# Key norms of the prefix pairs: from a full-width scaling of the keys to row factors per token

### Which function is being tuned?

```python
def l2norm(x, eps=1e-6):
    return x * lax.rsqrt(jnp.sum(x * x, axis=-1, keepdims=True) + eps)

# q,k (B,T,H,Dk), v (B,T,H,Dv), g/beta (B,T,H), s0 (B,H,Dk,Dv).
# S_t = exp(g_t) (I - beta_t k_t k_t^T) S_{t-1} + beta_t k_t v_t^T,  o_t = S_t^T q_t.
```

### Which lines change?

The keys stay unnormed. The squares are now the weights and a matrix of two columns (ones on one half of the partitions each) moves against them, so that the sums come out with tokens on partitions, 8 columns in all; the root and the reciprocal are taken of those. With N the inverse norms of the keys on the diagonal, the products k k^T are those of raw keys with N on both sides; the system is solved in a form scaled by N on one side, so that only row factors are needed: `KN` is N, `KNB` beta N, `KNNB` beta N N. `KNB` scales the values, `KNNB` the products k k^T, and `BW` is made from `KNNB`. The turn of the keys waits for the root (`nr`) and no longer for the scaled keys (`n2`). A scratch area for transfers is declared smaller.

```diff
-EGC, EGE, ETOT, BETA, DT, G8, BW, DTE = 0, 8, 16, 24, 28, 32, 40, 44
-TS_COLS = 48
+EGC, EGE, ETOT, BETA, DT, G8, BW, DTE, KN, KNB, KNNB = 0, 8, 16, 24, 28, 32, 40, 44, 48, 52, 56
+TS_COLS = 60
...
-        bones = sb(pair_stack, "bones", [P, P])
+        halves_of = sb(pair_stack, "halves_of", [P, 2])
...
         def pe_head(eng, g):
...
-            for j in range(2):
-                last = eng.matmul(banks[:, 5, j * 256:j * 256 + 256], bones[:], k_sq[:, j, :], start=True, stop=True)
+            for c in range(2):
+                for j in range(2):
+                    last = eng.matmul(banks[:, 5, 4 * c + 2 * j:4 * c + 2 * j + 2], k_sq[:, j, chunk_cols(c)], halves_of[:],
+                                      start=True, stop=True)
             last.then_inc(ms["bu"], 1)
...
         def pe_pair(eng, g):
...
-            q.need("n2")
-            eng.wait_ge(tok_exp, g + 1)
+            q.need("nr")
             for c in range(2):
                 pe_turn(eng, 3 + 2 * c, 0, [in_p[:, K_IN + j, chunk_cols(c)] for j in range(4)]).then_inc(ms["turn"], 1)
...
         def act_norms(eng, g):
...
-            eng.activation(k_sq[:].rearrange("p a b -> p (a b)"), banks[:, 5, :], ACT.Sqrt, bias=eps[:]).then_inc(ms["nr"], 1)
+            eng.activation(tsc[:, g % 2, 0:2, KN:KN + 4], v3(banks[:, 5, 0:8], 2), ACT.Sqrt, bias=eps[:]).then_inc(ms["nr"], 1)
...
         def dve_head(eng, g):
             tt, q = eng.tensor_tensor, Pair(eng, g)
             eng.wait_ge(tok_exp, g + 1)
             ts = tsc[:, g % 2, 0:2]
-            tt(ts[:, :, BW:BW + 4], ts[:, :, BETA:BETA + 4], ts[:, :, EGC + 4:EGC + 8], ALU.mult)
             tt(ts[:, :, DTE:DTE + 4], ts[:, :, DT:DT + 4], ts[:, :, EGE:EGE + 4], ALU.mult)
             q.need("nr")
-            eng.reciprocal(k_sq[:], k_sq[:])
-            eng.drain()
-            keys = in_p[:, K_IN:K_IN + 2, :]
-            tt(keys, keys, k_sq[:], ALU.mult).then_inc(ms["n2"], 1)
+            eng.reciprocal(ts[:, :, KN:KN + 4], ts[:, :, KN:KN + 4])
+            eng.drain()
+            tt(ts[:, :, KNB:KNB + 4], ts[:, :, BETA:BETA + 4], ts[:, :, KN:KN + 4], ALU.mult)
+            eng.drain()
+            tt(ts[:, :, KNNB:KNNB + 4], ts[:, :, KNB:KNB + 4], ts[:, :, KN:KN + 4], ALU.mult)
+            eng.drain()
+            tt(ts[:, :, BW:BW + 4], ts[:, :, KNNB:KNNB + 4], ts[:, :, EGC + 4:EGC + 8], ALU.mult)
+            eng.drain()
...
-                for name, o, col in (("kd", EGE + 4, 0), ("wk", BW, 0), ("tv", BETA, 256)):
+                for name, o, col in (("kd", EGE + 4, 0), ("wk", BW, 0), ("tv", KNB, 256)):
...
-                    stt(at, banks[:, 3 + 2 * c + h % 2, h // 2 * P:h // 2 * P + P], q.ts[c][:, BETA + h:BETA + h + 1], at,
+                    stt(at, banks[:, 3 + 2 * c + h % 2, h // 2 * P:h // 2 * P + P], q.ts[c][:, KNNB + h:KNNB + h + 1], at,
...
-    nc = bacc.Bacc("TRN2", target_bir_lowering=False, num_devices=CORES)
+    nc = bacc.Bacc("TRN2", target_bir_lowering=False, num_devices=CORES, dynamic_dma_scratch_size=8192)
```

More of the change, by code:

```diff
@@ L1357, in program @@
         per_pair = dict(
-            tqk=1, bu=1, nr=1, n2=1, lg=2, dec_g=2, dec_x=2, turn=2, scaled=2, kq=4, s0=2, st_t=4, sts=2, xl=24, sx=12,
+            tqk=1, bu=1, nr=1, lg=2, dec_g=2, dec_x=2, turn=2, scaled=2, kq=4, s0=2, st_t=4, sts=2, xl=24, sx=12,
             yl=24, sy=12, uw=2, uws=2, ws=2, delta=2, gst=2, gates=4, th=4, la=1, lm=1, lsq=1, ch=2, xw=2,
@@ L3050, in _ @@
             dve.memset(raw12[:], 0.0)
-            dve.memset(bones[:], 0.0)
+            dve.memset(halves_of[:], 0.0)
             dve.drain()
-            for r in (LOW, HIGH):
-                dve.memset(bones[r, r], 1.0)
+            for h, r in enumerate((LOW, HIGH)):
+                dve.memset(halves_of[r, h:h + 1], 1.0)
             for state in prompt_state.values():
```

### What does the profiler show before the change?

The page is one execution under the profiler, slowest core; times in us unless marked ns, Lnnn a source line. Parts: engine busy times, 40 slices in busy tenths (PEclk is TensorE's granted clock), DMA queues, the critical chain, the costliest instruction groups (busy, mean ns, idle before and its releaser), DMA issues.

```text
span 1506.9 us, 28066 instructions; the slowest of 8 cores (1485.1 to 1506.9 us)
## 1 busy us (share of the span) xinstructions
PE 1190.3 (79%) x10827; PEld 1031.5 (68%) x10827; DVE 932.2 (62%) x2050; ACT 578.1 (38%) x986; POOL 252.4 (17%) x694
## 2 busy tenths in 40 slices
PE   4756588679897798978888867677676888999994
PEld 3634477458685586766878756566676858999994
DVE  5657376466674666755858548585742636666655
ACT  4431552242513515236154154435232535444342
POOL 3610205003132023230310402223110000000000
PEclk8878799889998899997979878787876989999997
DMA  6682332614135142333512250211136404555552
GB/s 182 191 256 94 122 120 99 209 43 157 67 108 158 73 135 71 118 100 138 170 51 100 73 148 16 75 50 49 51 100 197 154 15 126 163 174 170 167 168 88
DMA packets 82214, 178.77 MB, mean 119 GB/s; under 512 B 12144, under 2 KB 42256, under 8 KB 81696
## 3 DMA queue, kind: packets, MB, share of 16 engines
q1 hardware_dynamic: 81440, 176.41, 37.5%
q10 hardware_dynamic: 640, 0.56, 0.1%
HBM read 145.37 MB, written 31.57 MB: 117 GB/s over the span
## 4 chain that ended last, share of the span: by engine, by line
PE 38%; DVE 24%; DMA 11%; ACT 11%; DVEq 8%; issue 4%; ACTq 2%; POOL 0%; POOLq 0%; SPq 0%
DMA raw_sb<-w 7%; PE banks L437 6%; PE banks L1696 6%; PE banks L438 6%; PE banks L439 5%; DVE wlo_sb L1012 5%; ACT whi_sb L843 4%; DVE uc_sb L1105 3%; PE banks L1421 2%; DMA ldb_sb<-x_t 2%; DVE k_sq_sb L2686 2%; PE banks L1848 2%; DVE rstd_sb L1158 1%; DVEq L1087 1%; PE banks L1798 1%
## 5 line engine op out<-in xcount | busy, mean ns | idle before, releaser
L437 PE MATMUL banks<-hh_sb,whi_sb 128*128 128x272 f32 (+3 forms) x1136 | 406.3, 358 | 75.4 <-DVE wlo_sb L1012 30.8
L438 PE MATMUL banks<-hh_sb,wlo_sb 128*128 128x272 f32 (+3 forms) x1136 | 378.3, 333 | 0.0
L439 PE MATMUL banks<-hl_sb,whi_sb 128*128 128x272 f32 (+3 forms) x1136 | 377.2, 332 | 0.0
L437 PEld LDWEIGHTS banks<-hh_sb,whi_sb 128*128 128x128 f32 x1136 | 233.8, 206 | 105.4 <-issue 39.7
L439 PEld LDWEIGHTS banks<-hl_sb,whi_sb 128*128 128x128 f32 x1136 | 233.7, 206 | 14.0
L1012 DVE TENSOR_TENSOR wlo_sb<-raw_sb,whi_sb 128x1024 fp32r<-128x1024 f32 x136 | 168.6, 1241 | 120.1 <-ACT whi_sb L843 119.3
L438 PEld LDWEIGHTS banks<-hh_sb,wlo_sb 128*128 128x128 f32 x1136 | 234.8, 207 | 9.8
L843 ACT ACTIVATE whi_sb<-raw_sb 128x1024 fp32r<-128x1024 f32 x136 | 142.7, 1051 | 96.4 <-DMA raw_sb<-w 81.8
L1105 DVE SCALAR_TENSOR_TENSOR uc_sb<-ust_sb,par_sb,uc_sb 128x512 f32<-128x512 f32 (+1 forms) x120 | 83.4, 695 | 21.0 <-ACT uc_sb L906 13.2
L920 ACT ACTIVATE uc_sb<-uc_sb 128x512 f32<-128x512 f32 (+2 forms) x44 | 23.6, 537 | 189.2 <-DVE uc_sb L1105 159.6
L437 PE MATMUL banks<-g_hi_sb,whi_sb 128*128 128x272 f32 x176 | 53.4, 303 | 9.6 <-DVE x_sb L1214 5.5
(11 more groups left out here) (492 smaller groups left out, 2411.3 us busy)
## 6 DMA issues: line engine op xcount, KB each, us to landing
raw_sb<-w SPq DMA_DIRECT2D x136, 512.0 KB, 3.7
whi_sb<-kept_dram SPq DMA_DIRECT2D x42, 512.0 KB, 5.1
wlo_sb<-kept_dram SPq DMA_DIRECT2D x42, 512.0 KB, 6.2
uc_dram<-uc_sb SPq DMA_DIRECT2D x36, 256.0 KB, 2.3
in_p_sb<-uc_dram SPq DMA_DIRECT2D x14, 512.0 KB, 5.6
kept_dram<-whi_sb SPq DMA_DIRECT2D x12, 512.0 KB, 5.6
kept_dram<-wlo_sb SPq DMA_DIRECT2D x12, 512.0 KB, 6.6
ldb_sb<-x_t SPq DMA_DIRECT2D x24, 256.0 KB, 4.4
```

What stands on the lines that cost most here:

```text
L437: eng.matmul(out, xh, yh, start=first, stop=False)
L438: eng.matmul(out, xl, yh, start=False, stop=False)
L439: return eng.matmul(out, xh, yl, start=False, stop=last)
```

### How long did it take before?

| what | before |
|---|---|
| time, median of 3 runs | 1512.43 us |
| span of the profiled execution (core 7, the slowest) | 1506.9 us |
| spans of the 8 cores | 1485.1 to 1506.9 us |
| mean granted clock of TensorE, core 7 | 0.876 of full speed |
| TensorE matmuls busy | 1190.3 us (79%) |
| VectorE busy | 932.2 us (62%) |
| ScalarE busy | 578.1 us (38%) |
| the seven pairs' heads, first and last reciprocal start | 177.1 us, 774.7 us |

### What was expected?

TensorE's waits through the key norms' reciprocal in seven prefix pairs were taken as the bound. Four late pairs 16 us plus three early 13 us made 29; four fifths, put at 24 us, gave 1488 us, range 1477 to 1502.

### What happened to the run time?

The edit saved 1.7% of the run time.

The changed kernel is faster: against the kernel before, run beside it, its time has the ratio 0.9834, with a 95% interval of 0.9801 to 0.9868. Of 1512.4 us that is 1487.3 us, about 25 us less. (The plain median of all its four runs, 1496.59 us, is not used: two of the four had one die at a lower clock, and the comparison leaves such runs out.)

A forecast was written before the change was run, and what follows sets the result against it.

The forecast's parts named there:

- The mechanism: In the seven prefix pairs, TensorE's waits run through the key norms' reciprocal; the change lets the turn go after an 8-column root.
- All seven reciprocals lie on the path: In the seven prefix pairs, the chain of waits runs through the key norms' reciprocal, seven times 3.35 us, about 2%.
- The small vector operations run beside the turn: In the prefix pairs, VectorE's remaining small operations after the root were to run while TensorE turns the keys.
- Two products of the sums become eight, and cost TensorE 1.05 us a pair: Key sums on TensorE: eight products with 128x128 weights take about 1.8 us in place of 0.73, 1.05 us more.
- In the four late pairs the turn comes 3.9 us sooner, 16 us in all: Pairs starting after the one before ended: decay product ends at 306.75, just behind the root; turn 3.9 us sooner, 16 us.
- In the three early pairs VectorE's hold goes, and the decay product runs at the full clock, 13 us in all: Pairs whose head lies inside the pair before: no 3.44 us idle before the decay product, 4.3 us each, 13 us.
- The clock's share: Decay product in the three early pairs: 1.9 us gained a pair, from 3.78 us at the lower clock to 1.88.
- The added products: Extra key-sum products on TensorE in the three early pairs: 1.05 us a pair taken off the gain.
- Weight splits and loads take a fifth back: Weights' splits and loads, also in the chain of waits, take back some of 29 us; four fifths, 24 us, counted on.

### Why was the prediction right, and where its steps missed?

The main cause of the gain is the wait for VectorE's full-width reciprocal (3.35 us) and product (0.69 us) of the key norms, which stood on the path in all seven prefix pairs. With both put back behind the root and waited for, in the four pairs that start late, the part with the pairs got 17.8 us longer; in the three that begin early, 11.6 us; the change had made it 26.3 us shorter. The same work in the four late pairs, in a hole where VectorE was idle, cost nothing, and the smaller scratch area alone gave a ratio of 1.0009.

The forecast was 1488 us, in a range of 1477 to 1502 us. The measured ratio, 0.9834, puts the kernel at 1487.3 us. The mechanism was right. That the number came within 1 us is partly luck: an added cost that was put too high made up for waits and clock losses that the sum didn't have. Step by step:

- *All seven reciprocals lie on the path.* Right. In the chain of waits before the change, followed in order of time on core 7, all seven stand, from 177.12 to 774.79 us. The changed kernel's chain has none among its costliest lines, and each pair reached its first product k k^T 3.5 to 5.7 us sooner (mean of eight cores).
- *The small vector operations run beside the turn.* Right: they take 0.95 us (303.21 to 304.16 in the second pair) and end before the turn starts at 305.80.
- *Two products of the sums become eight, and cost TensorE 1.05 us a pair.* Wrong. They become four, each recorded as two passes. At the full clock the narrow sums run from 369.60 to the next product at 370.50, 0.90 us, where the wide ones took 0.76 us (376.60 to 377.36): 0.14 us more. At the lower clock, in the second pair of core 7, the narrow form took 1.71 us, and the wide one, put back into the changed kernel, 1.49 us. With it the kernel's ratio stayed at 0.983.
- *In the four late pairs the turn comes 3.9 us sooner, 16 us in all.* The sum was near, 17.7 us, but it is made of other terms. The turn itself came 3.1 us sooner (mean of four pairs and eight cores). It now starts when the decay product ends, and that was taken to end at 306.75 us by one window of one core, in which TensorE's clock was high again early. There it started 4.3 us behind the squares; the means over the cores, before the change, are 4.4, 5.8, 6.8 and 5.5 us, and it often runs at the low clock. What the step left out is the gain behind the turn, 1.35 us: without the idle time the clock doesn't fall a second time. That these two made up for each other is luck.

The second pair of core 7 shows both. Windows from the first matmul behind the pass's norms, first before the change, then after (the clock is the number ahead of the last two: 0.50 is the lower level, 1.2 GHz, 1.00 the upper, 2.4 GHz, and what lies between is a mean of both):

```profile
core 7: us, PE busy (x) PEld busy (x) DVE busy (x) ACT busy (x) POOL busy (x), PEclk, DMA share, GB/s
298.00:301.40 3.40, 3.39 (x12) 2.82 (x12) 0.88 (x3) 2.52 (x7) 0.00 (x0) 0.54 0.00 0
301.40:303.80 2.40, 2.40 (x13) 2.05 (x13) 0.00 (x0) 2.32 (x5) 0.71 (x3) 1.00 0.00 0
303.80:305.70 1.90, 1.89 (x5) 0.57 (x3) 0.24 (x2) 1.80 (x5) 0.00 (x0) 1.00 0.00 0
305.70:310.60 4.90, 0.00 (x0) 0.00 (x0) 4.04 (x2) 3.09 (x5) 0.00 (x0) 0.73 0.00 0
310.60:315.20 4.60, 4.55 (x15) 3.74 (x16) 2.08 (x6) 0.78 (x2) 0.00 (x0) 0.55 0.00 0
```

```profile
core 7: us, PE busy (x) PEld busy (x) DVE busy (x) ACT busy (x) POOL busy (x), PEclk, DMA share, GB/s
295.10:298.90 3.80, 3.75 (x12) 3.22 (x12) 0.93 (x3) 2.88 (x8) 0.00 (x0) 0.50 0.69 272
298.90:303.40 4.50, 4.50 (x16) 3.92 (x16) 0.35 (x2) 4.29 (x11) 0.71 (x3) 0.50 0.00 0
303.40:305.80 2.40, 2.40 (x5) 1.00 (x4) 0.52 (x4) 1.68 (x2) 0.00 (x0) 0.71 0.00 0
305.80:308.30 2.50, 2.50 (x16) 2.01 (x14) 1.86 (x6) 1.10 (x3) 0.00 (x0) 1.00 0.00 0
```

Before, the clock is up at 301.4, falls in the 4.9 us without a matmul, and the turn and what follows run at 0.55. After, it stays at 0.50 until past 303.4, which delays the decay product, and from the turn on it is 1.00. The turn comes 2.0 us sooner against the start of the squares, the first product k k^T 4.0 us.

- *In the three early pairs VectorE's hold goes, and the decay product runs at the full clock, 13 us in all.* The hold was right, and 13.4 us were measured, but the terms are others, and they made up for each other. The idle time went as said: the decay product starts 3.4, 3.4 and 2.9 us sooner behind the squares (means of eight cores). The clock's share, put at 1.9 us a pair from one core, was seen on core 7 in the third pair (1.98 us in place of 3.78), but over the cores it is 1.7, 1.1 and 0.8 us. The added products, put at 1.05 us, cost hardly anything. In their place the third pair has a new wait: on all eight cores TensorE now idles 1.1 us ahead of the first product k k^T, until ScalarE has made the decays' exponentials, where before it didn't idle. In the fifth pair three cores idled there before, 1.1 us each, and all eight do after, 1.4 us each.
- *Weight splits and loads take a fifth back.* Four fifths of the 29 us would be 23 us and not the 24 that were taken, which is 1 us of the forecast. The size was about right (31.1 us gained at the first products k k^T, 26.3 left at the end of the pairs, 24.7 in the mean span), but most of what could be traced lies elsewhere. Of the 4.8 us, 1.7 are lost in the third pair, 1.7 in the sixth and 0.9 in the seventh (means of eight cores). In the third pair part of it is the clock. On core 7, over the same 98 matmul records, before and then after:

```profile
395.44:405.00 9.56, 7.28 (x98) 5.77 (x98) 5.38 (x16) 3.99 (x9) 0.00 (x0) 1.00 0.02 8
```

```profile
383.41:394.50 11.09, 8.89 (x98) 6.88 (x98) 5.42 (x16) 6.05 (x12) 0.00 (x0) 0.85 0.17 64
```

The columns are those of the windows above: 9.56 us at 1.00 became 11.09 us at 0.85, 1.5 us given back, since the granted clock fell there. That is core 7. Before the change the clock fell in this stretch on three of the eight cores too, after it on six, so in the mean the stretch explains about 0.5 of the 1.7 us. Where the rest is lost stays open; most of it comes over 45 us later, and weight splits and loads aren't ruled out there.

In the stretch TensorE idles 2.2 to 2.3 us, while VectorE makes the factors of the levels, in every trace, whether the clock falls or not. The new wait of 1.1 us just ahead of it goes with more falls. The third pair has that wait in the four kernels whose third pair is the changed one, and the clock fell on 26 of their 32 cores. It doesn't have it in the kernel before, in the one with the scratch area alone, and in the one with the work put back in the early pairs, and there the clock fell on 7 of 24 cores. So neither idle time decides it alone.

In the sixth pair VectorE has the dense sections' work to do first: it comes to its first use of k k^T 4.9 us after that product has started, where it was 3.5 us (means of eight cores), and in the seventh 3.3 us, where it was 2.5. This was read from the traces; no run was made that takes it away.

The Trainium skill, "TensorE: Matmul & The Clock Gate", Part 1, says that the clock is granted at 1.2 or 2.4 GHz by how busy the array has been lately, and that the point at which it changes shifts from run to run. The trace agrees with both: matmuls of one kind and size, 128x512, started 0.43 us apart at 0.50 and 0.23 us apart at 1.00, and the clock was up 3.4 us behind the restart in the trace before the change and still low 8.3 us behind it in the trace after.

### What carries over to other kernels?

A reduction's result is best brought to the layout in which it is smallest before the costly function is taken of it: with tokens on partitions 8 columns needed the reciprocal, and not 512, and it went from 3.35 us to 0.20. When a factor can be moved along an algebraic chain into row factors that are applied anyway, its full-width product goes as well, and the big operands stop waiting for it. What such a step is worth is read from the wait that it ends: the same 4.1 us of vector work cost 17.8 us in four pairs where TensorE waited for it, and nothing where it fell into idle time. And a forecast from the rows of one core can be right in its sum by terms that cancel, so each term is best checked over all cores.

### What did the runs show of the hardware?

- One wait costs more than its length on TensorE. 4.96 us of idle time ahead of eight transposes were followed by transposes of 1.97 us, which took 1.04 us without the wait; 3.44 us ahead of the decay product were followed by 3.78 us in place of 1.98. With the waits put back into the changed kernel (4.62 and 4.00 us) the transposes took 1.69 us and the decay product 3.78 us again. Taking a wait away gives both.
- The level of the clock before a wait isn't safe to read off one core. The same stretch of the program, on the same core, ran at 0.54 for 3.4 us and then at 1.00 in one trace, and at 0.50 for 8.3 us in the other, and the decay product started 4.3 us behind the squares in the one and 6.8 us in the other.
- A product of f32 with very few moving columns isn't near free: four with 128x128 weights and 2 columns took 0.90 us at the full clock (0.22 us each), two with 256 columns 0.76 us (0.38 us each).
- A reciprocal costs VectorE far more per column than a product: 3.35 us against 0.69 us for 512 columns of f32, and 0.20 against 0.17 us for 8. The Trainium skill, "VectorE: DVE Perf Modes", First, the fixed hardware budget, says that the reciprocal is made by an iterative divide repeated eight times; the trace has a factor of 4.9 at 512 columns, which fits an operation of several rounds, though not eight times the product's time.
